# A hybrid decoder layer (attention, state-space scan, cross-attention, experts): decay rows of the scan spread by DMA, two products moved from GpSimd to VectorE, the weight split issued ahead of the stages' exponentials, the experts' gather turned round, and the last expert tile taken by halves

### Which function is being tuned?

```python
u = rmsnorm(h, norm_mix_w)
q, k, v, z, xbc, dt_raw = split(u @ w_in)
attn = sliding_window_attention(q, k, v, sinks)          # 16 heads, window 128
# Mamba-2 scan: 32 heads in 4 groups, chunks of 128 tokens
a_cum = cumsum(dt * a_heads)                             # per head, along the chunk
lmat  = exp(where(causal, a_cum[l] - a_cum[s], -inf))    # decay between two tokens
cb    = C[l] . B[s]                                      # per group
y     = (cb * lmat) @ (x*dt) + (C * exp(a_cum)) @ state_before + x * d_skip
y     = y * silu(z)
y     = y * rsqrt(mean(y*y per group of 512 channels)) * norm_w
merged = gate0 * (attn @ w_attn_o) + gate1 * (y @ w_ssm_o)
h = h + merged @ w_out
h = h + cross_attention(...)
t = rmsnorm(h, norm_ffn_w); top 4 of 32 experts per token
for e in range(32):
    g, up = split(t @ w_gu[e] + b_gu[e])                 # 1024 x 2048
    h = h + gate[:, e] * ((clip(up)+1) * g*sigmoid(1.702*g) @ w_dn[e] + b_dn[e])
out = rmsnorm(h, final_norm_w)
```

### Which lines change?

The cumulated decays are also computed with tokens along the free dimension, written to DRAM once, and read back with one transfer for each group and chunk that repeats the eight rows over 128 partitions; the stage `decays` of TensorE is gone, and its VectorE and ScalarE parts work on eight heads at once (`gaps`, `masked`). The scale of the scan's norm is no longer applied to `yt`: the sums of squares are first added on VectorE, two products with one column give them per token, and the scale is applied where the product with `w_ssm_o` leaves its bank. GpSimd's products (attention probabilities, gate of the scan) are on VectorE. The weight split of a tile is issued ahead of all stages but `pt` and the late ones. The expert gather holds the selection and streams the tokens in 4 products instead of 16; ScalarE moves the result, and TensorE turns it in four blocks. The last down tile is loaded in two halves, and the last additions use four banks; the final norm runs on each half of the tokens by itself.

```diff
-    out += [x(3)[1], x(3)[0]] + so(1) + so(2)
+    out += [x(3)[0]] + so(1) + [x(3)[1]] + so(2)
...
-        z = LAST_TILE["x", g] + 2
+        z = LAST_TILE["x", g] + 1
         put(z + 1, "xt", g)
         put(z + 2, "state", g)
-        for q in range(4):
-            put(z + 1 + q, "decays", g, q)
-            put(z + 2 + q, "y", g, q)
-        put(z + 6, "norm", g)
+        for c in range(NT):
+            put(z + c, "gaps", g, c)
+            put(z + 1 + c, "masked", g, c)
+            put(z + 2 + c, "y", g, c)
+        ready = max(z + 5, LAST_TILE["so", (g - 1, 1)]) if g else z + 5
+        put(ready, "yparts", g)
+        put(ready + 2, "norm", g)
...
+        put, cur = overlay(113 * KB)
+        cte = put("cte", [P, GH, P])
+        gm = [put(f"gm{c}", [P, GH, P]) for c in range(NT)]
+        acum_t = put("acum_t", [SH, NT, P])
+        scratch = nc.dram_tensor("decay_rows", (SG, NT, GH, P), F32, kind="Internal").ap()
...
-            for j in range(2 * TILES - RING):
+            for j in range(2 * TILES - RING - 1):
                 refill(end, j, experts)
+            j = 2 * TILES - RING - 1
+            wait_tiles(sp, end * (UNROLL * TILES) + (j + 1))
+            for part in range(2):
+                cols = slice(2 * D * part, 2 * D * part + 2 * D)
+                sp.dma_start(ring[j % RING][:, cols], w_dn[experts[1], DN_TILES - 1, :, cols]
+                             ).then_inc(S(f"last_half{part}_loaded"), 16)
...
+                    for c in range(NT):
+                        res = mm(bank[4][0:SH, (c + 1) * P:(c + 2) * P], a_t[:, c, :], upto[:, :], start=False, stop=True,
+                                 skip_group_check=True)
+                    res.then_inc(S("bank4_full"), 1)
...
-                elif what == "decays":
-                    g, q = arg
-                    c, half = divmod(q, 2)
-                    use.claim(4)
-                    for i in range(4):
-                        head = GH * g + 4 * half + i
-                        res = mm(bank[4][:, i * P:(i + 1) * P], a_t[:, c, head:head + 1].to_broadcast([P, P]),
-                                 upto[:, :], start=i == 0, stop=True, skip_group_check=True)
-                    res.then_inc(S("bank4_full"), 1)
-                    use.next(4)
+                elif what in ("gaps", "masked", "yparts"):
+                    pass
...
-                    pe.wait_ge(S("ysq_made"), g + 1)
+                    pe.wait_ge(S("ysq_added"), g + 1)
                     use.claim(5)
-                    for m in range(TK):
-                        res = mm(bank[5][:, 0:T], ones[:, :], ysq[:, m, :], start=m == 0, stop=m == TK - 1)
+                    for c in range(NT):
+                        res = mm(bank[5][:, c:c + 1], ysq[:, 0, c * P:(c + 1) * P], ones[:, 0:1], start=c == 0, stop=True,
+                                 skip_group_check=True)
...
-                for k in range(KD):
-                    rows_of = slice(2 * P * (k // 2) + k % 2, 2 * P * (k // 2) + 2 * P, 2)
-                    for c in range(NT):
-                        res = mm(bank[4][:, k * SLOTS:(k + 1) * SLOTS], u2[:, c, rows_of], sel[:, c, :],
-                                 start=k == 0 and c == 0, stop=c == 1, skip_group_check=True)
+                for c in range(NT):
+                    for n in range(2):
+                        res = mm(bank[4][SLOTS * n:SLOTS * n + SLOTS, :], sel[:, c, :], u2[:, c, TN * n:TN * n + TN],
+                                 start=c == 0, stop=c == 1, skip_group_check=True)
                 res.then_inc(S("gathered"), 1)
+
+            def turn_rows(nth):
+
+                pe.wait_ge(S("xg_made"), nth)
+                for j in range(TK):
+                    first_col = 2 * P * (j // 2) + j % 2
+                    res = tr(bank[4][:, j * P:(j + 1) * P], xg[:, first_col:2 * P * (j // 2) + 2 * P:2], ident[:, :])
+                res.then_inc(S("rows_turned"), 1)
...
+                if not last:
+                    turn_rows(it + 3)
...
-            for q in range(DN_TILES):
+            for q in range(DN_TILES - 1):
                 down_tile(end, TILES + GU_TILES + q, q)
+            w = ring[(2 * TILES - 1) % RING]
+            for kk in range(4):
+                if kk % 2 == 0:
+                    pe.wait_ge(S(f"last_half{kk // 2}_loaded"), 16)
+                for n in range(2):
+                    cols = slice(D * kk + TN * n, D * kk + TN * n + TN)
+                    res = mm(bank[2][SLOTS * n:SLOTS * n + SLOTS, :], ae[:, 4 * (DN_TILES - 1) + kk, :], w[:, cols],
+                             start=False, stop=kk == 3, skip_group_check=True)
+            res.then_inc(S("moe_tiles"), 1)
+            pe.wait_ge(S("oex_made"), end * UNROLL + 2)
+            pe.wait_ge(S("back_made"), end * UNROLL + 2)
+            pe.wait_ge(S("up_clamped"), end * UNROLL + 2)
+            pe.wait_ge(S("tokens_added"), end * (2 * UNROLL) + 3)
             for c in range(NT):
-                combine(end * UNROLL + 2, c)
+                for n in range(2):
+                    r = slice(SLOTS * n, SLOTS * n + SLOTS)
+                    res = mm(bank[6 + n if c == 0 else n][:, :], back[r, c * P:(c + 1) * P], oex[r, :], start=True,
+                             stop=True)
+                res.then_inc(S("combined"), 1)
...
+                elif what == "gaps":
+                    g, c = arg
                     if c == 1:
-                        use.full(4)
-                        if 4 * g + q > 2:
-                            act.wait_ge(S("cte_made"), 2 * g + q - 2)
-                        A_(ea[:, :, :], bank[4][:, :].rearrange("p (i l) -> p i l", i=4), ACT.Exp
-                           ).then_inc(S("ea_made"), 1)
-                    act.wait_ge(S("bank4_free"), use.n[4] + 1)
-                    A_(seg[par][:, :, :], seg[par][:, :, :], ACT.Exp).then_inc(S("lmat_made"), 1)
-                    use.next(4)
-                elif what == "y":
-                    g, q = arg
-                    if q == 3:
-                        act.wait_ge(S("yz_made"), g + 1)
+                        act.wait_ge(S("rows1_loaded"), 16 * (g + 1))
                         if g:
-                            act.wait_ge(S("yvar_made"), g)
-                        A_(ysq[:, :, :], yt[:, :, :], ACT.Square).then_inc(S("ysq_made"), 1)
-                elif what == "norm":
+                            act.wait_ge(S("y_made"), 2 * g)
+                        A_(cte[:, :, :], gm[1][:, :, :], ACT.Exp).then_inc(S("ea_made"), 1)
+                    act.wait_ge(S("gaps_made"), 2 * g + c + 1)
+                    A_(gm[c][:, :, :], gm[c][:, :, :], ACT.Exp).then_inc(S("lmat_made"), 1)
...
-                turn = 1 + max([i for i, s in enumerate(now) if s[0] == "pt"], default=-1)
-                if not any(s[0] == "scores" for s in now):
-                    turn = len(now)
-                for what, *rest in now[:turn]:
+                late = [s for s in now if s[0] in LATE]
+                for what, *rest in [s for s in now if s[0] == "pt"] + late:
                     stage(what, rest)
                 split_dense(t + HL)
-                for what, *rest in now[turn:]:
+                for what, *rest in [s for s in now if s[0] != "pt" and s not in late]:
...
+            def move_rows(nth):
+
+                act.wait_ge(S("gathered"), nth)
+                A_(xg[:, :], bank[4][:, :], ACT.Copy).then_inc(S("xg_made"), 1)
...
-                    V.reciprocal(stat[:, m + 12:m + 16], stat[:, m + 4:m + 8]).then_inc(S("sums_turned"), 1)
+                    ch.done(V.reciprocal(stat[:, m + 12:m + 16], stat[:, m + 4:m + 8]))
+                    ch.wait()
+                    for hd in range(2):
+                        for c, cols in ((1, slice(0, T)), (0, slice(T, T + P))):
+                            i = m + 12 + 2 * c + hd
+                            res = V.tensor_scalar(sc[par][:, hd, cols], sc[par][:, hd, cols], stat[:, i:i + 1],
+                                                  None, ALU.mult)
+                    res.then_inc(S("probs_made"), 1)
...
-                    if g == 0 and q == 0:
+                elif what == "gaps":
+                    g, c = arg
+                    dve.wait_ge(S(f"rows{c}_loaded"), 16 * (g + 1))
+                    if c == 1:
+                        dve.wait_ge(S("ea_made"), g + 1)
+                    for i in range(GH):
+                        head = GH * g + i
+                        res = V.tensor_scalar(gm[c][:, i, :], gm[c][:, i, :], acum[:, c, head:head + 1], 0.0,
+                                              ALU.subtract, ALU.min)
+                    res.then_inc(S("gaps_made"), 1)
+                elif what == "masked":
+                    g, c = arg
+                    if g == 0 and c == 0:
                         for b, count in cb_uses:
                             dve.wait_ge(S(f"bank{b}_free"), count)
-                    use.full(4)
+                    dve.wait_ge(S("lmat_made"), 2 * g + c + 1)
```

(120 more changed lines are left out.)

113 lines of the change are left out of this document (39 added, 74 removed).

### What does the profiler show before the change?

One profiled execution on the slowest core, in us unless ns is written; L12 is line 12 of the kernel. 1 busy time (PEld: TensorE's weight loads), 2 busy tenths in 40 slices (PEclk: granted clock), 3 DMA queues, 4 the chain that ended last, 5 costly groups with the idle time before them and its releaser, 6 DMA issues.

```text
span 1486.0 us, 19617 instructions
## 1 busy us (share of the span) xinstructions
PE 1411.4 (95%) x7839; PEld 837.9 (56%) x7839; DVE 538.0 (36%) x934; ACT 367.2 (25%) x546; POOL 78.5 (5%) x132
## 2 busy tenths in 40 slices
PE   6999888699999899999999999999999999999996
PEld 6988878577889774444444444444444444444442
DVE  5666766666755441221222212122122221212212
ACT  5774565336445430100000000010000000001001
POOL 1110000000060000000000000000000000000000
PEclk9999989899999989999999999999999999999998
DMA  6433323335585478999999999999999999999994
GB/s 209 143 114 118 118 80 112 108 104 213 170 304 194 180 320 325 426 427 427 430 428 426 430 428 426 430 428 426 430 428 426 430 428 427 430 428 427 430 428 193
DMA packets 65451, 477.36 MB, mean 321 GB/s; under 512 B 5664, under 2 KB 6816, under 8 KB 40704
## 3 DMA queue, kind: packets, MB, share of 16 engines
q1 hardware_dynamic: 64560, 473.74, 78.1%
q0 software_dynamic: 848, 3.02, 0.6%
HBM read 475.68 MB, written 1.05 MB: 321 GB/s over the span
## 4 chain that ended last, share of the span: by engine, by line
PE 80%; DVE 2%; issue 2%; ACT 2%; DMA 1%; DVEq 0%; ACTq 0%
PE bank L806 30%; PE bank L816 15%; PE bank L493 15%; PE bank L830 9%; PE bank L878 5%; PE bank L858 1%; PE bank L840 1%; PE bank L606 1%; DMA raw<-in_w_gate 1%; DVE w_lo L1283 1%; ACT w_hi L934 0%; PE bank L849 0%; PE bank L679 0%; PE bank L867 0%; PE bank L657 0%
## 5 line engine op out<-in xcount | busy, mean ns | idle before, releaser
L806 PE MATMUL bank<-ring,xe 128*64 128x512 f32 x2048 | 448.6, 596 | 0.8 <-DVE xe L1771 0.8
L806 PEld LDWEIGHTS bank<-ring,xe 128*64 128x64 f32 x2048 | 144.6, 137 | 299.9 <-issue 298.9
L816 PE MATMUL bank<-ring,ae 128*64 128x512 f32 x1024 | 225.2, 592 | 0.0
L1283 DVE TENSOR_TENSOR w_lo<-raw,w_hi 128x2048 fp32r<-128x2048 f32 (+1 forms) x66 | 153.4, 2329 | 74.4 <-ACT w_hi L934 74.1
L1765 DVE TENSOR_TENSOR h<-bank,h 128x512 f32<-128x512 f32 x128 | 82.5, 686 | 255.6 <-PE bank L878 255.6
L493 PE MATMUL bank<-xta,w_hi 128*128 128x256 f32 x912 | 172.8, 290 | 0.4 <-issue 0.4
L1753 DVE TENSOR_SCALAR gg<-bank 128x512 f32<-128x512 f32 x32 | 22.1, 692 | 379.2 <-PE bank L806 379.2
L816 PEld LDWEIGHTS bank<-ring,ae 128*64 128x64 f32 x1024 | 73.4, 137 | 146.4 <-issue 145.8
L493 PEld LDWEIGHTS bank<-xta,w_hi 128*128 128x128 f32 x912 | 144.7, 194 | 3.1 <-issue 2.2
L830 PEld LDWEIGHTS bank<-sel,u 128*128 128x128 f32 x1024 | 127.4, 202 | 23.8 <-issue 22.7
L1224 ACT ACTIVATE gs<-gg 128x512 f32<-128x512 f32 x32 | 20.2, 630 | 462.3 <-DVE gg L1753 462.3
(11 more groups left out here) (288 smaller groups left out, 1298.0 us busy)
## 6 DMA issues: line engine op xcount, KB each, us to landing
ring<-in_w_gu SPq DMA_DIRECT2D x128, 2048.0 KB, 23.5
ring<-in_w_dn SPq DMA_DIRECT2D x64, 2048.0 KB, 22.6
raw<-in_w_in SPq DMA_DIRECT2D x24, 1024.0 KB, 5.1
raw<-in_w_ssm_o SPq DMA_DIRECT2D x8, 1024.0 KB, 5.0
raw<-in_w_gate SPq DMA_DIRECT2D x8, 1024.0 KB, 5.2
raw<-in_w_ckv SPq DMA_DIRECT2D x8, 1024.0 KB, 5.5
raw<-in_w_attn_o SPq DMA_DIRECT2D x4, 1024.0 KB, 5.1
raw<-in_w_out SPq DMA_DIRECT2D x4, 1024.0 KB, 5.2
```

Of the source, the lines that this page charges most:

```text
L806: res = mm(bank[b][SLOTS * n:SLOTS * n + SLOTS, :], xe[:, 2 * k + kk, :], w[:, at:at + TN], start=False, stop=k == GU_TILES - 1 and kk == ...
L816: res = mm(bank[2][SLOTS * n:SLOTS * n + SLOTS, :], ae[:, 4 * q + kk, :], ring[m % RING][:, cols], start=False, stop=q == DN_TILES - 1 and ...
L1283: V.tensor_tensor(w_lo[t % HL][:, :, 0:width], raw[t % RAW][:, :, 0:width], w_hi[t % HL][:, :, 0:width].bitcast(F32), ALU.subtract).then_i ...
```

### What were the times without the change?

| | |
|---|---|
| time before, median of 3 runs (range) | 1488.81 us (1487.17 to 1489.86) |
| profiled execution: its own time, its span | 1487.92 us, 1486.0 us |
| busy in the span: TensorE, VectorE, ScalarE, GpSimd | 1411.4, 538.0, 367.2, 78.5 us |
| mean granted TensorE clock | 0.977 of full speed |
| TensorE busy in 0:100, 100:200, 200:300, 300:400 us | 84.5, 89.0, 81.3, 97.2 us |
| VectorE busy in the same stretches | 62.3, 64.0, 66.6, 68.5 us |
| granted clock in the same stretches | 0.97, 0.96, 0.87, 1.00 |
| from one expert's first gate-up matmul to the next (1009.32, 1037.92 us) | 28.60 us |
| of these gate-up matmuls, down matmuls and the gather | 13.95, 7.04 and 3.98 us |
| one turn of four 128x128 blocks (L858), in the same stretch | 0.75 us |
| last expert: its down matmuls begin, last addition ends, last scaling ends | 1463.44, 1476.29, 1482.86 us |

### What did the forecast say?

The expert part was taken as bound by transfers, 29.4 us an expert at 428 GB/s, with TensorE nearly level. Sum: 1488.8 - 22 (before the experts) - 10 (tail) - 1.5 (earlier refills) = 1455 us, between 1439 and 1470.

### Faster or slower?

Change in run time: -3.4%.

The changed kernel took 1438.06 us (median of 4 runs, 1434.78 to 1439.53), beside 1487.99 us for the kernel before: a ratio of 0.9662, with an interval of 0.9640 to 0.9684, or 50 us less. The profiled execution took 1437.74 us, with a span of 1436.0 us and a mean granted clock of 0.987.

A forecast was written before the change was run, and what follows sets the result against it.

The forecast's parts named there:

- the hiding place of the gather: Expert part: almost none of the gather's 47 us shows in the time, as TensorE will wait for tiles.
- the dense term: Dense part before the experts start: 22 us of net gain, moving the whole stream of transfers forward.
- three terms: Gains of 22 us before the experts, 10 us in the tail and 1.5 us from an earlier start of refills.
- the rest, waits and VectorE's load together: Dense part: waits shrink, but VectorE takes 13 us of probabilities and 5 us of gate, giving back 12 us of norm.
- The gather's saving: Expert part: about 1.5 us an expert, 47 us in all, almost none in the time at 29.4 us an expert.
- The start of the stream: First expert: being faster, it may start the refills 1 to 2 us sooner; 1.5 us in the sum.
- The tail: Behind the last transfer: 22.8 us before, about 13 us after with half a tile left, 10 us gained.
- The rival that was named: Scan groups wait on decay transfers and VectorE; expert-tile waits lower the clock: about 1500 us; slower was given 0.04.

### Why the prediction missed: the direction and the hiding place of the gather were right, the dense term was half of what was measured

The forecast was 1455 us, with 33.5 us of gain in three terms; the kernel took 1438.06 us, 50 us less than before. The main cause of the measured outcome is the scan stretch of the dense part, from TensorE's last wait in the attention to its wait for the scan's output. It went from 260.3 to 220.5 us, which is 40 of the 50 us, and it did so in two ways: TensorE's busy time fell by 26.2 us, and its idle time by 13.8 us.

1. The dense term failed. All that lies ahead of the experts was put at 22 us and brought 41. The forecast had 28 us of TensorE's work leave, 1 us come, and took about 5 us off in all, because VectorE, 62 to 68% busy, took over GpSimd's products. The work left nearly as forecast (26.2 us less busy time; 3.0 us came and not 1). The step that failed is the rest, waits and VectorE's load together: its sign was wrong, and the idle time became shorter by 13.8 us. The trace of the kernel before had the waits: 7.3 us for the bank that the decay products were to write, 5.8 us behind the norm's reciprocal, and 10.5 us in one piece in front of the product with `w_ssm_o` of group 2. All three hung on steps that the change removes, shortens or moves.

   VectorE's load was mis-sized too. The probabilities took 12.9 us on GpSimd and were priced so, but 8.1 us on VectorE, all in the attention, which took 117.3 us before and 117.1 us after. In the scan stretch VectorE's work fell, from 170.1 to 160.9 us. Yet its queue had a price: TensorE waited 11.6 us for the masked decays, in three waits, and in all three VectorE was busy to the end with work that stood ahead of the masks. In or right behind these waits the granted clock was at its lower level (1.2 GHz) for 17 us in all. The products that multiply the masked decays and the state (stage `y`) took 23.5 us; in two kernels where the wait was 2.0 and 3.8 us they took 18.2. By that comparison the new wait cost an estimated 5 us beyond its own length.

2. Single steps, each undone in the changed kernel, show that no one of them made it. With the norm of before (four wide products, a reciprocal over 256 tokens, a multiplication of all of `yt`) the kernel took 12.4 us more, but 8.1 us of waits in it come from the place that the norm's products got, behind another user of their bank; with the tile order of before 9.3 us more; with the 64 decay products computed again, unread, 8.9 us more; with the weight split behind the stages 7.3 us more, with an interval that overlaps the changed kernel's. By the traces the scan stretch alone grew by 8.3, 3.4, 6.4 and 5.6 us, together 24 of its 40 us. These are no shares that add up: the tile order was worth 3.4 us in this stretch of the changed kernel, and 6.1 us in the kernel before, which took 4.7 us less with the new order alone. With the old order and with the split moved, another 4.1 us each lie in the first two experts, where the code is the same and the granted clock was 0.92 instead of 1.00. What GpSimd's products on VectorE did was not tried by itself, nor was the old data path of the decays with its waits for the bank; the other 16 us are not divided further.

3. The gather's saving was forecast to vanish, and it did. TensorE's own pace went from 28.60 to 27.17 us an expert, but 12.58 MB at 428 GB/s take 29.4 us, and from 851 us on the kernel ran at 29.39 us an expert, with 34.1 us of waits for down tiles in all. From the third expert to the last, 829.3 us became 828.5 us. With the old gather put back (16 products with 64 columns each) the kernel took 1441.95 us, 4 us more, with intervals that overlap, where a saving of 1.4 us for each of 32 experts would be 46 us. The transfers left no room already before; it did not show in any wait, only in loads that took ever longer to land, 19.6 us early and 35.6 us late. The Trainium skill, in "DMA: Bandwidth & Descriptors", section Bandwidth, puts the ceiling of the DMA ports at 435 GB/s; the trace agrees, with 428 GB/s held over 800 us. The same section gives about 358 GB/s as what each of two cores gets when both stream; no run here shows that, as one core was at work.

4. The start of the stream was put at 1.5 us: a faster first expert lets the refills start sooner. The first two experts took 54.7 us before and 48.5 us after, 6.2 us less, but most of that is the clock. It was 0.91 in this stretch before, where the second gather took 5.49 instead of 3.98 us, and 1.00 after. In other executions with the changed expert part the same stretch took 48.5 us at 1.00, 49.9 at 0.97, and 52.5 and 52.7 at 0.92. By that an estimated 4 to 5 of the 6.2 us are the clock's, and 1 to 2 are left, about what was forecast. Why the clock differs there between executions is not known; in the measured 50 us this part is luck.

5. The tail, from the last transfer to the end, was put at 10 us of gain and brought about 4. The step that failed is that TensorE would stand ready when the last half tile landed. The last transfer ended near 1417.4 us, but TensorE was then just finishing 4.4 us of turning, additions and biases between the last two experts, and had a whole down tile ahead of the halved one, which it reached at 1420.99 us. The halves were not waited for. What the tail gained lies between the last down product and the end, 11.4 us instead of 15.5: four banks instead of two for the last additions, the norm by halves and the earlier table load, none of them tried singly.

6. The rival that was named, waits in every scan group and a lower clock to 1500 us, has its first half in the trace: the masked decays are waited for in three groups, up to 5.1 us. In or right behind these waits the clock fell, but not enough to lose the gain. It did not fall with the waits for expert tiles: it was 1.00 from 1000 to 1100 us and from 1300 to 1390 us, with TensorE 94% busy.

### What carries over to other kernels?

When a stage is paced by one engine's queue, list that engine's waits in it one by one before pricing a change, and ask of each whether it hangs on a step that goes; here the waits were a third of the gain in that stage and carried the wrong sign in the estimate. Price work that moves to another engine by that engine's own rows, and then ask what stands ahead of it in its queue: VectorE had less to do and still came late three times. Where two resources are within 3% of each other, look for the slower one in how the landing time of loads grows, and expect a saving on the other to last only until the buffers' lead is spent. Of a last load cut in parts, ask first what the consuming engine still has in its queue when the load lands.

### What did the runs show of the hardware that was not expected?

- Work can be cheaper in another place. The same 64 products (128 records) took 20.7 us in the kernel before, where 24 of the records fell in spans at the lower clock (mean 426 ns, the others 286 ns), and 15.6 us put back unread into the changed kernel, all at the full clock. TensorE's busy time rose by only 10.3 us in the stretch there. The other 5.3 us came back in the scan's `y` products: with the waits ahead of them filled they ran at the full clock (273 and 280 ns each) instead of partly at the lower one (means of 365 and 325 ns).
- Executions of the same instructions differ. The point at which TensorE ends its last wait in the attention lay between 114.5 and 119.4 us over eight profiled executions. The two ends of one pair, 117.3 us in the kernel before and 114.5 us in the same kernel with another tile order later on, have the same instructions up to there; the granted clock was 0.97 in the one and 1.00 in the other. A few microseconds between single traces are to be read from stretches with fixed ends, not from the span.
- Requests beside a saturated stream: a down tile asked for at 1371.44 us landed at 1409.50 us, 38 us later, while 428 GB/s flowed throughout. At that rate eight such tiles take an estimated 39 us (2.10 MB each), which would be the requests ahead of it in a ring of nine.
